# Output projections begun among softmax rounds, turned heads and tiles in PSUM, and another share of VectorE in a two-block network kernel

## The chip, the cores and the metric

The kernel runs on one core of one Trainium2 chip. The metric is the device time of one execution in microseconds (us), the median of three runs. The core has five engines with their own instruction streams: TensorE (PE, matmuls, with weight loads shown as PEld), VectorE (DVE), ScalarE (ACT), GpSimd (POOL) and SyncE (SP, which here only issues DMAs). They synchronise by semaphores.

## What is computed

A network of two blocks over 256 tokens of width 1024 (batch one), with 256 context tokens beside them in block one. All products are in float32.

- Block one, two layers: a SwiGLU feed-forward, a mixer, another SwiGLU feed-forward, each behind a modulated norm and added to the residual. The first mixer is a short convolution, the second grouped attention of 8 query and 2 key heads with rotary positions.
- Block two, two layers. In each: a mixer of two head groups (stick-breaking attention, and retention with rotary positions), cross-attention of 4 heads to 256 memory tokens, and an expert stage (PEER).

```python
def second_block(x, mem, ...):
    for l in range(DEPTH):
        x = x + head_group_mixer(rmsnorm(x, mix_norm[l]), w_in[l], sb_norm[l], ret_norm[l], w_out[l])
        x = x + memory_cross_attn(rmsnorm(x, xa_norm[l]), rmsnorm(mem, mem_norm[l]),
                                  xa_wq[l], xa_wkv[l], xa_wo[l])
        x = x + peer_ffn(rmsnorm(x, peer_norm[l]), peer_wq[l], peer_keys[l], peer_u[l], peer_v[l])
    return rmsnorm(x, final_norm)
```

The expert stage finds for each token and head the 16 best of 128 x 128 single-neuron experts, multiplies the token with their rows of `expert_u`, applies gelu and a softmax gate, and sums their rows of `expert_v`. The kernel computes the products with all rows, 128 units of `expert_u` and 128 of `expert_v` a layer, the weights of experts not chosen being zero.

## The kernel before

**Products and weights.** A float32 product is made of three matmuls (`product3`, L606 to L608) over operands split in a high part (fp32r) and a low remainder: low by high, high by high, high by low. The weights stream through the core in units of 128 x 1024 (512 KB). SyncE issues the DMA of a unit into one of four slots of `raw` (`issue`, L449); ScalarE copies it to `high` (L1277); VectorE (`low_parts`, L1765) or GpSimd (`low_part`, L567) subtracts to make `low`; TensorE waits for `low_ready` in `take` and multiplies. Before SyncE issues unit n it waits until `low` of unit n - 4 is made, which frees the slot of `raw`. SyncE's queue is one list: what stands behind that wait waits too.

**Who makes `low`.** VectorE makes it in block one. In block two GpSimd takes it over for the first units of a layer, up to the constant `UNITS_POOL` (L65): all of the mixer, cross-attention, the search and the units of `expert_u`, and the first units of `expert_v`. VectorE makes it for the rest.

**Output stage of the experts.** The activations of the 128 units (128 x 256 each) were written to DRAM (`acts_spill`). SyncE brings them back by pairs of units into `acts_in`, which holds two pairs (`acts_load`, L525 to L529), each load behind the issue of every second raw unit (L538 to L544). VectorE multiplies an activation with the gate weights in `weigh` (L2447): `weighed_hi`, `weighed`, and `weighed_lo` as their difference. TensorE's `output` (L1212) multiplies it with the unit, 12 matmuls of 512 columns that add up over all 128 units in four PSUM banks. VectorE's loop (L2462 to L2468) has in iteration j: wait until TensorE has used unit j, weigh unit j + 2, make `low` of unit j + 4.

**Attention.** `softmax_heads` (L802) runs rounds: scores (L798), exponent on ScalarE, values (L820), a flip of the sums (L810). In the last rounds there are no scores of a later head to compute beside the exponents. `out_tiles` (L762) is the output projection, eight tiles of eight k-steps, begun when the last head's result is split.

**Norms.** A tile of the residual is squared and the squares are added up by VectorE in `gather` (L1751). Where an operation of VectorE has both its inputs in SBUF, it and GpSimd's operations show up in the trace as taking turns.

**Mixer of block two.** The rotary turn of the retention heads is `q*cos + turn(q)*sin`; `turn(q)` is made by TensorE with the matrix `turn_ret` (L1045), the products and sums by VectorE (L2199, L2202, L2218). Between them TensorE makes the keys of the memory (`memory_keys`), the stick sums (L1060), and the retention scores. `scaled_tile` (L2148) evacuates a projected tile to `r_qk`. The memory's scaled tiles (`mem`, L2182) and the expert query's scaled tiles (`h2`, L2344) stand in SBUF, and their low parts are made from there.

## Time and profile before

| | us |
|---|---|
| median of three runs | 3621.69 |
| lowest and highest run | 3616.22, 3624.16 |
| the profiled execution's own time | 3620.47 |
| its span, first to last instruction | 3618.7 |
| TensorE busy | 3559.0 (98%) |
| VectorE busy | 2606.5 (72%) |
| ScalarE busy | 1585.3 (44%) |
| GpSimd busy | 1028.0 (28%) |

In the rows below a timeline line has the start, the duration, the engine with the line of the kernel, the operation, what it writes and reads, the shapes, and in brackets how long the engine stood idle before it and what ended that. Matmuls are pipelined, so that their pace is read from their starts and not from their durations. PE's L606, L607 and L608 are the three matmuls of a product. SPq is SyncE's DMA queue; its line shows the time of the issue and not of the transfer.

### The profile page before, as it was taken

To read this page: it belongs to the slowest core of one execution; us is meant where nothing else is said; L and a number is where in the kernel's file an instruction comes from. 1 tells how busy PE (TensorE), PEld (TensorE's weight loads), DVE (VectorE), ACT (ScalarE), POOL (GpSimd) and SP (SyncE) were. 2 spreads that over 40 slices of the span, in tenths; PEclk is the share of its full clock that TensorE was granted. 3 is DMA by queue.
4 is the path that set the end of the run, shared out by engine and by line. 5 is a ranking of instruction groups with operands and counts; after the bars stand their busy time and mean duration, and the time that the engine had idled before them with its cause. 6 is when DMAs were issued, how large, how long until landed. Compare 5 with 4: busy or idle time off the path is not lost.

```text
span 3618.7 us, 65624 instructions
## 1 busy us (share of the span) xinstructions
PE 3559.0 (98%) x22742; PEld 3266.2 (90%) x22742; DVE 2606.5 (72%) x4691; ACT 1585.3 (44%) x2204; POOL 1028.0 (28%) x436
## 2 busy tenths in 40 slices
PE   9999999999999999999999999999999999999999
PEld 7888888888888879998999999888889999998887
DVE  7868787777874566645479676888743697668887
ACT  3223323223322355456555555444465555554443
POOL 0000000000000000045688777000267687881000
PEclk9999999999999999999999999999999999999999
DMA  7555544554543324663467666777745476667776
GB/s 254 187 168 164 168 134 146 168 186 146 174 157 101 104 71 145 197 215 117 148 188 234 222 220 227 247 249 254 244 148 159 146 240 215 220 226 240 253 252 211
DMA packets 203269, 682.64 MB, mean 189 GB/s; under 512 B 22497, under 2 KB 24673, under 8 KB 193889
## 3 DMA queue, kind: packets, MB, share of 16 engines
q1 hardware_dynamic: 174162, 570.31, 48.9%
q10 hardware_dynamic: 28944, 110.11, 8.7%
q8 instruction: 107, 1.75, 0.2%
q14 instruction: 56, 0.46, 0.0%
HBM read 643.63 MB, written 36.70 MB: 188 GB/s over the span
## 4 chain that ended last, share of the span: by engine, by line
PE 83%; DVE 9%; issue 2%; POOL 2%; DMA 2%; ACT 1%; SPq 0%; DVEq 0%; POOLq 0%; ACTq 0%
PE bank L606 25%; PE bank L607 25%; PE bank L608 25%; POOL low L567 2%; PE bank L1193 2%; DVE low L1765 1%; PE bank L820 1%; DVE best_p L2320 1%; DVE top_i L2320 1%; DMA acts_in<-acts_spill 1%; PE bank L798 1%; DVE best L2316 1%; DVE sums L2385 0%; DVE sums L2388 0%; DVE choice L2391 0%
## 5 line engine op out<-in xcount | busy, mean ns | idle before, releaser
L567 POOL TENSOR_TENSOR low<-raw,high 128x1024 fp32r<-128x1024 f32 x432 | 1027.8, 2385 | 2246.4 <-DVE low L1765 1920.2
L1277 ACT ACTIVATE high<-raw 128x1024 fp32r<-128x1024 f32 x1040 | 1092.0, 1056 | 1230.0 <-PE bank L608 870.7
L606 PE MATMUL bank<-h_lo,high 128*128 128x256 f32 (+1 forms) x4080 | 1250.2, 306 | 9.3 <-DVE h_lo L1842 3.2
L607 PE MATMUL bank<-h_hi,high 128*128 128x256 f32 (+1 forms) x4080 | 1246.0, 305 | 0.0
L608 PE MATMUL bank<-h_hi,low 128*128 128x256 f32 (+1 forms) x4080 | 1246.0, 305 | 0.0
L606 PEld LDWEIGHTS bank<-h_lo,high 128*128 128x128 f32 x4080 | 779.7, 191 | 45.0 <-issue 5.3
L607 PEld LDWEIGHTS bank<-h_hi,high 128*128 128x128 f32 x4080 | 779.7, 191 | 32.7 <-issue 0.7
L608 PEld LDWEIGHTS bank<-h_hi,low 128*128 128x128 f32 x4080 | 779.8, 191 | 32.1
L1765 DVE TENSOR_TENSOR low<-raw,high 128x1024 fp32r<-128x1024 f32 x612 | 732.3, 1218 | 30.8 <-ACT high L1277 29.5
L606 PE MATMUL bank<-low,weighed_hi 128*128 128x512 f32 x1024 | 390.5, 381 | 6.2 <-DVE weighed_lo L1765 6.2
L607 PE MATMUL bank<-high,weighed_hi 128*128 128x512 f32 x1024 | 389.5, 380 | 0.0
L608 PE MATMUL bank<-high,weighed_lo 128*128 128x512 f32 x1024 | 389.2, 380 | 0.0
L1868 DVE CUSTOM_DVE_ANT_0 late_junk<-late_raw,cond_rows 128x1024 f32<-128x1024 f32 x256 | 313.1, 1223 | 6.5
L606 PE MATMUL bank<-up_lo,high 128*128 128x512 f32 (+1 forms) x768 | 273.2, 356 | 3.2 <-DVE low L1765 1.7
L607 PE MATMUL bank<-up_hi,high 128*128 128x512 f32 (+1 forms) x768 | 272.8, 355 | 0.0
L608 PE MATMUL bank<-up_hi,low 128*128 128x512 f32 (+1 forms) x768 | 272.8, 355 | 0.0
L1611 ACT ACTIVATE acts_out<-bank 128x256 f32<-128x256 f32 x256 | 98.4, 384 | 329.5 <-PE bank L608 329.4
L606 PEld LDWEIGHTS bank<-low,weighed_hi 128*128 128x128 f32 x1024 | 194.1, 190 | 36.8 <-DVE weighed_lo L1765 4.9
L608 PEld LDWEIGHTS bank<-high,weighed_lo 128*128 128x128 f32 x1024 | 194.4, 190 | 27.9
L607 PEld LDWEIGHTS bank<-high,weighed_hi 128*128 128x128 f32 x1024 | 194.4, 190 | 27.3
L2432 DVE TENSOR_TENSOR weight_of<-bank,weight_of 128x512 f32 x128 | 88.4, 691 | 152.5 <-ACT weight_of L1645 151.5
L1812 DVE SCALAR_TENSOR_TENSOR x<-bank,mod,x 128x256 f32<-128x256 f32 (+1 forms) x136 | 60.6, 480 | 166.0 <-PE bank L608 164.7
(337 smaller groups left out, 4607.8 us busy)
## 6 DMA issues: line engine op xcount, KB each, us to landing
raw<-in_experts SPq DMA_DIRECT2D x512, 512.0 KB, 3.4
raw<-in_w SPq DMA_DIRECT2D x176, 512.0 KB, 4.2
late_raw<-in_mod_late ACTq DMA_DIRECT2D x64, 1024.0 KB, 4.9
acts_spill<-acts_out ACTq DMA_DIRECT2D x128, 256.0 KB, 2.3
acts_in<-acts_spill SPq DMA_DIRECT2D x128, 256.0 KB, 3.6
raw<-in_w_in SPq DMA_DIRECT2D x56, 512.0 KB, 4.2
raw<-in_w SPq DMA_DIRECT2D x64, 384.0 KB, 3.2
raw<-in_w SPq DMA_DIRECT2D x64, 320.0 KB, 3.6
```

The source lines that it names most:

```text
L567: pool.tensor_tensor(low[:, col], raw[:, col], high[:, col].bitcast(f32), ALU.subtract)\
L606: pe.matmul(out, a[0], b[1], start=start, stop=False, **more)
L607: pe.matmul(out, a[0], b[0], start=False, stop=False, **more)
L608: return pe.matmul(out, a[1], b[0], start=False, stop=stop, **more)
L1193: mm = pe.matmul(out, hot_rows[:, 1 + g % 2, q, :], hot_gated[:, g % 2, q].rearrange("p a n -> p n a"), start=True, stop=True)
L1277: act.activation(high[:, slot * UNIT:(slot + 1) * UNIT], raw[:, slot * UNIT:(slot + 1) * UNIT], ACT.Copy)\
L1611: act.activation(by_halves(acts_out[:, j % 4, :]), unpaired(ps[j % 2][:, 0:TOK]), ACT.Gelu)\
L1765: return dve.tensor_tensor(lo, whole, hi.bitcast(f32), ALU.subtract)
L1812: ins = dve.scalar_tensor_tensor(out=out, in0=bank, scalar=mod[:, bass.ds(j * 2 + col, 1)], in1=old, op0=ALU.mult, op1=ALU.add)
L1868: dve.tensor_tensor_reduce(out=late_junk, in0=late_raw[:, (2 * slot + u) * UNIT:(2 * slot + u + 1) * UNIT], in1=cond_rows[:, stream, :], s ...
L2320: mark(dve.max_index(where(g)[:, lo], values(g)[:, lo], src(g)))
L2432: dve.tensor_tensor(out, sums[:, 1], out, ALU.add).then_inc(S["spread_copied"], 1)
```

## The change

- `UNITS_POOL` is three units smaller. GpSimd makes `low` up to unit 0 of the output stage; VectorE makes those of units 1 and 2 before its loop, and in iteration j of the loop that of unit j + 3 in place of j + 4, and one behind the loop. SyncE's program is unchanged.
- In axial attention and in cross-attention the first two tiles of the output projection are begun in pieces of 3 or 2 k-steps behind the last softmax rounds, in score banks (`first_tiles`, `first_out`); the code that adds them to the residual reads those banks.
- Where a projection follows a norm tile by tile (`to_sbuf` with `ready`, the expert query), the first two tiles are done up to k = 6 for both before k = 7 (`project_couple`).
- In the last residual before block two VectorE makes `low` ahead of the gained copy's low part, for seven of eight tiles.
- The first square of a norm of block two stands in PSUM.
- The `turn_ret` matmuls are gone: VectorE turns each retention tile as it evacuates it, with tables of cosine and signed sine that are multiplied with the norm's factor (`turned_tile`). Three of the memory's key tiles come ahead of the stick sums and two behind the retention scores, in other banks. GpSimd's pause ends with `stick_in` in place of `head_ready`.
- The memory's and the expert query's scaled tiles stand in PSUM, in halves of banks 6 and 7, and are made and lowered in pairs, with a wait between pairs.

```diff
-UNITS_POOL = UNITS_ROUTED + NK
+UNITS_POOL = UNITS_ROUTED + NK - (SLOTS - 1)
...
+        def scaled_tile_of(k):
+            return ps[6 + k % 2][:, k % 2 * TOK:(k % 2 + 1) * TOK]
...
+        def first_out(count):
+            return score_bank(count - 3), score_bank(count - 2)
...
-                pool.wait_ge(S["head_ready"], T["head_ready"].next(4))
+                pool.wait_ge(S["stick_in"], T["stick_in"].next(SBH))
                 for slot in range(SLOTS):
                     low_part(slot)
-                low_parts(UNITS_POOL - UNITS_H - SLOTS)
+                low_parts(UNITS_POOL - 1 - UNITS_H - SLOTS)
+                low_part(0)
...
+            def first_tiles(rhs, banks):
+
+                w, done = {}, {0: 0, 1: 0}
+
+                def part(o, n=KD):
+                    if o not in w:
+                        w[o] = take()
+                    tiles = range(done[o], min(done[o] + n, KD))
+                    done[o] = tiles.stop
+                    for k in tiles:
+                        mm = paired3(banks[o][:, 0:TOK], [part[:, k * P:(k + 1) * P] for part in w[o]], rhs(k), k == 0,
+                                     k == KD - 1)
+                    return mm
+                return part
...
+            def out_tiles(rhs, n, ready=None, gained=False, begun=None):
 
                 for o in range(KD):
                     wait("residual_added")
+                    if begun and o < 2:
+                        begun(o).then_inc(unit_used, 1)
+                        continue
                     if gained and o >= 2:
 
                         pe.wait_ge(S["split"], T["split"].value(o - 1))
                     project(ps[4 + o % 2][:, 0:n], rhs, ready=None if o else ready)
...
+            def project_couple(outs, rhs, ready):
+
+                w = [take() for _ in outs]
+
+                def tiles(n, ks):
+                    for k in ks:
+                        if n == 0:
+                            ready(k)
+                        mm = paired3(outs[n], [part[:, k * P:(k + 1) * P] for part in w[n]], rhs(k), k == 0, k == KD - 1)
+                    return mm
+
+                for n in range(len(outs)):
+                    tiles(n, range(KD - 1))
+                for n in range(len(outs)):
+                    tiles(n, (KD - 1,)).then_inc(unit_used, 1)
...
+                    for o, tiles in begin.get(n - count, ()):
+                        begun(o, tiles)
...
+            begun = first_tiles(pair(ao_hi, ao_lo), first_out(len(items)))
             softmax_heads(items, score, 2,
-                          lambda h, o, kt: av[:, kt, h // 4 * HD:(h // 4 + 1) * HD], 1, 512)
-            out_tiles(pair(ao_hi, ao_lo), TOK)
+                          lambda h, o, kt: av[:, kt, h // 4 * HD:(h // 4 + 1) * HD], 1, 512,
+                          begun, {-1: [(0, 3)], 0: [(0, 3)], 1: [(1, 3)], 2: [(1, 3)]})
+            out_tiles(pair(ao_hi, ao_lo), TOK, begun=begun)
...
-                wait("split", KD)
+                wait("tile_low", KD)
                 T["normed"].next(KD)
-                for c in range(4):
-                    pe.matmul(ps[4 + c][:, :], mix_const("turn_ret"), r_qk[:, 2 * c:2 * c + 2, :], start=True, stop=True)\
-                        .then_inc(S["head_turned"], 1)
+                for c in range(3):
+                    memory_keys(c, 4 + c)
...
-                wait("head_ready", 4)
                 for hd in range(RH):
                     q, k = r_qk[:, hd, :], r_qk[:, 4 + hd, :]
                     pe.matmul(ps[hd][:, 0:TOK], k[:, 0:P], q, start=True, stop=True)
                     pe.matmul(ps[hd][:, TOK:SPAN], k[:, P:TOK], q[:, P:TOK], start=True, stop=True)\
                         .then_inc(S["ret_scored"], 1)
+                memory_keys(3, 7)
+                keys_kept(2)
                 memory_keys(4, 6)
...
+                begun = first_tiles(pair(x_o_hi, x_o_lo), first_out(len(items)))
                 softmax_heads(items, score, 3,
-                              lambda hd, o, kt: x_v[:, kt, (2 * hd + o) * P:(2 * hd + o + 1) * P], 2, TOK)
-                out_tiles(pair(x_o_hi, x_o_lo), TOK, gained=True)
+                              lambda hd, o, kt: x_v[:, kt, (2 * hd + o) * P:(2 * hd + o + 1) * P], 2, TOK,
+                              begun, {-1: [(0, 2)], 0: [(0, 2)], 1: [(1, 2)], 2: [(1, 2), (0, 2)]})
+                out_tiles(pair(x_o_hi, x_o_lo), TOK, gained=True, begun=begun)
...
+                        if c == 0:
+                            project_couple([ps[n][:, 0:TOK] for n in range(2)], scaled_x, tile_scaled)
+                        elif c > 1:
+                            project(ps[c % 4][:, 0:TOK], scaled_x)
...
-                    old, new = [sq[:, 0, cols] if part is None or k == end else part for end in (1, KD - 2)]
+                    old = sq[:, 0, cols] if part is None else part
+                    new = sq[:, 0, cols] if part is None or k == KD - 2 else part
...
+                    if gained and o < KD - 1:
+                        low_parts(units)
                     if gained:
 
                         dve.wait_ge(S["residual_added"], T["residual_added"].value(o + 3))
                         lower_gained(o, x[:, o, :], gained, vecs2[:, o:o + 1])
-                    low_parts(units - (then is not None and o == KD - 1))
+                    if not gained or o == KD - 1:
+                        low_parts(units - (then is not None and o == KD - 1))
...
+                def turned_tile(c):
+
+
+                    bank, other = ps[c % 4], swapped[:, c % 2]
+                    wait("unit_used")
+                    for here, there in ((slice(0, 64), slice(64, P)), (slice(64, P), slice(0, 64))):
+                        mark(dve.tensor_tensor(by_halves(other[here, :]), unpaired(bank[there, 0:TOK]),
+                                               by_halves(inverse_sin[there, :]), ALU.mult))
+                    settle()
+                    mark(dve.tensor_tensor(unpaired(bank[:, 0:TOK]), unpaired(bank[:, 0:TOK]), by_halves(inverse_cos), ALU.mult))
+                    settle()
+                    dve.tensor_tensor(by_halves(r_qk[:, c, :]), unpaired(bank[:, 0:TOK]), by_halves(other), ALU.add)\
+                        .then_inc(S["evacuated"], 1)
...
+                for out, table in ((inverse_cos, cos_r), (inverse_sin, sin_r)):
+                    mark(dve.tensor_tensor(out, inverse_tile, table, ALU.mult))
+                settle()
                 for c in range(4):
-                    scaled_tile(r_qk[:, c, :], c)
+                    turned_tile(c)
...
+                for pair in range(0, KD, 2):
+                    for k in (pair, pair + 1):
+                        dve.scalar_tensor_tensor(out=scaled_tile_of(k), in0=mem_raw[:, k, :], scalar=layer_vecs[:, 24 + k:25 + k],
+                                                 in1=ps[7][:, 0:TOK], op0=ALU.mult, op1=ALU.mult).then_inc(S["scaled"], 1)
+                    for k in (pair, pair + 1):
+                        mem_low(k)
+                    wait("tile_low", 2)
...
-                    lower(h2_lo[:, k, :], h2[:, k, :], h2_hi[:, k, :]).then_inc(S["tile_low"], 1)
+                    lower(h2_lo[:, k, :], scaled_tile_of(k), h2_hi[:, k, :]).then_inc(S["tile_low"], 1)
...
                         tile_low(2 * c - 9)
+                        wait("tile_low", 2)
+                    for k in range(2 * c - 8, 2 * c - 6):
+                        dve.scalar_tensor_tensor(out=scaled_tile_of(k), in0=x2[:, k, :],
+                                                 scalar=layer_vecs[:, 32 + k:33 + k], in1=ps[7][:, 0:TOK],
+                                                 op0=ALU.mult, op1=ALU.mult).then_inc(S["scaled"], 1)
...
+                low_parts(SLOTS - 2)
                 with repeat(dve, NK // 4 - 1, all_t, {"unit_used": 4, "dve_step": 8, "high_ready": 4,
                                                       "acts_back0": 16, "acts_back1": 16}) as i:
                     for m in range(4):
                         wait("unit_used")
                         weigh(m + 2, i * 4 + (m + 2))
                         low_parts(1)
+                low_parts(1)
                 for m in range(2):
                     wait("unit_used")
                     weigh(m + 2, NK - 2 + m)
```

## Rows read from the trace of the kernel before

**Rows 1.** The page's head, its engines and its chain that ended last.
```profile
span 3618.7 us, 65624 instructions
PE 3559.0 (98%) x22742; PEld 3266.2 (90%) x22742; DVE 2606.5 (72%) x4691; ACT 1585.3 (44%) x2204; POOL 1028.0 (28%) x436
...
PE 83%; DVE 9%; issue 2%; POOL 2%; DMA 2%; ACT 1%; SPq 0%; DVEq 0%; POOLq 0%; ACTq 0%
```

**Rows 2.** Windows: stretch, length, busy PE to POOL, granted clock, DMA share, GB/s.
```profile
1340.00:1365.00 25.00, 22.25 (x151) 17.27 (x151) 13.15 (x40) 15.61 (x37) 0.00 (x0) 1.00 0.00 1
...
2252.00:2590.00 338.00, 335.31 (x1546) 291.52 (x1545) 297.62 (x510) 138.45 (x133) 4.11 (x2) 0.99 0.75 252
```

**Rows 3.** Timeline of PE in layer 0's output stage.
```profile
2365.74 0.38 PE L606 MATMUL bank<-low,weighed_hi 128*128 128x512 f32 x1
...
2373.51 0.38 PE L606 MATMUL bank<-low,weighed_hi 128*128 128x512 f32 x1
```

**Rows 4.** Timeline of DVE in the same stretch, 2366 to 2382 us.
```profile
2366.54 1.22 DVE L1765 TENSOR_TENSOR low<-raw,high 128x1024 fp32r<-128x1024 f32 x1
...
2373.28 0.43 DVE L2452 TENSOR_TENSOR weighed_hi<-acts_in,weight_of 128x256 fp32r<-128x256 f32 x1 [0.34 <-PE bank L608]
...
2379.23 0.43 DVE L2452 TENSOR_TENSOR weighed_hi<-acts_in,weight_of 128x256 fp32r<-128x256 f32 x1 [1.11 <-DMA acts_in<-acts_spill]
...
2380.37 1.22 DVE L1765 TENSOR_TENSOR low<-raw,high 128x1024 fp32r<-128x1024 f32 x1
```

**Rows 5.** SP's queue there; tile `acts_in`, layer 0, then layer 1's last line.
```profile
2368.57 0.33 SPq L529 DMA_DIRECT2D acts_in<-acts_spill  x1
...
2373.64 0.33 SPq L529 DMA_DIRECT2D acts_in<-acts_spill  x1
...
L529 SPq MOVE acts_in<-acts_spill x60: 29/29/29, 2264.5 to 2571.8; - x60
...
  DMA acts_in<-acts_spill: 10.2, 10
...
DMA to landing us min/median/max: 2.7/3.6/5.9
...
DMA to landing us min/median/max: 2.7/3.5/7.1
```

**Rows 6.** Timeline at the beginning of layer 0's output stage, DVE and PE.
```profile
2251.42 2.60 DVE L2452 TENSOR_TENSOR weighed_hi<-acts_in,weight_of 128x256 fp32r<-128x256 f32 x1
...
2257.02 0.48 PE L606 MATMUL bank<-low,weighed_hi 128*128 128x512 f32 x1 [2.02 <-DVE weighed_lo L1765]
```

**Rows 7.** Timeline of PE at the ends of axial attention and cross-attention.
```profile
1356.12 1.16 PE L820 MATMUL bank<-hot,av 128*128 128x128 f32 x8 [0.69 <-ACT hot L1375]
...
1362.54 0.38 PE L606 MATMUL bank<-ao_lo,high 128*128 128x256 f32 x1 [0.69 <-DVE ao_lo L1765]
...
1793.53 1.16 PE L820 MATMUL bank<-hot,x_v 128*128 128x128 f32 x8 [0.53 <-ACT hot L1375]
1795.62 0.38 PE L606 MATMUL bank<-x_o_lo,high 128*128 128x256 f32 x1 [0.93 <-DVE x_o_lo L1765]
```

**Rows 8.** Timeline of PE at the last residual of block one, and at a gather.
```profile
1553.34 0.35 PE L606 MATMUL bank<-up_lo,high 128*128 128x256 f32 x1 [1.11 <-DVE low L1765]
...
1570.92 0.35 PE L606 MATMUL bank<-h_lo,high 128*128 128x256 f32 x1 [1.27 <-issue]
...
1744.47 0.35 PE L606 MATMUL bank<-mixed_lo,high 128*128 128x256 f32 x1 [0.46 <-issue]
```

**Rows 9.** Timeline of the mixer of block two, layer 0: DVE, then PE.
```profile
1613.15 0.42 DVE L2151 TENSOR_TENSOR r_qk<-bank,hot 128x256 f32<-128x256 f32 x1 [2.26 <-PE bank L608]
...
1671.43 2.49 DVE L2218 TENSOR_TENSOR r_qk<-r_qk,turned 128x512 f32<-128x512 f32 x4
...
1657.82 5.29 PE L1045 MATMUL bank<-r_qk,tables_m 128*128 128x512 f32 x8
```

**Rows 10.** Timeline of the expert query, layer 0: DVE, then PE.
```profile
1843.75 3.98 DVE L1765 TENSOR_TENSOR h_lo<-h,h_hi 128x256 fp32r<-128x256 f32 x2
...
1848.12 0.33 PE L606 MATMUL bank<-low,p_q_hi 128*128 128x128 f32 x1 [1.92 <-DVE p_q_lo L1765]
```

More of the change, by code:

```diff
@@ L778, in to_sbuf @@
                     project_first([ps[u][:, 0:t] for u in range(4)], [rhs] * 4)
+                if ready:
+                    project_couple([ps[u][:, 0:t] for u in range(2)], rhs, ready)
                 for u in range(4 * fresh, n):
@@ L800, in scores, with softmax_heads @@
                 return score
-            def softmax_heads(items, score, scored, v, n_out, keys):
+            def softmax_heads(items, score, scored, v, n_out, keys, begun, begin):
                 key_tiles = keys // P
@@ L1522, in memory_values @@
                             .then_inc(S["evacuated"], 1)
-                for c in range(4):
-                    memory_keys(c, c)
+                for c in range(3):
+                    memory_keys(c, 4 + c)
                 for hd in range(SBH):
@@ L1843, in lower_gained, with add_last @@
                                          op0=ALU.mult, op1=ALU.subtract).then_inc(S["split"], 1)
-            def add_last(layer, sub, cols, streams, units, x=x1, sq=squares1, gained=None, then=None):
+            def add_last(layer, sub, cols, streams, units, x=x1, sq=squares1, gained=None, then=None, first=ps[4:6]):
                 for o in range(KD):
@@ L1851, in add_last @@
                     wait("unit_used", units)
-                    add_tile(o % 2, o, layer, sub, streams, x)
+                    add_tile(o % 2, o, layer, sub, streams, x, first if o < 2 else ps[4:6])
+                    if gained and o < KD - 1:
+                        low_parts(units)
                     if gained:
@@ L2121, in _ @@
             T["head_summed"].next(2)
-            add_last(1, 1, LAT, one, 1, then=(1, 2))
+            add_last(1, 1, LAT, one, 1, then=(1, 2), first=first_out(16))
             own_residual(KD)
@@ L2552, in constant_columns @@
     }
-    for name, half in (("turn_axial", 32), ("turn_ret", 64)):
-        turn = np.zeros((P, P))
-        for c in range(P):
-            if c // half % 2 == 0:
-                turn[c + half, c] = -1
-            else:
-                turn[c - half, c] = 1
-        one[name] = turn
+    half, turn = 32, np.zeros((P, P))
+    for c in range(P):
+        if c // half % 2 == 0:
+            turn[c + half, c] = -1
+        else:
+            turn[c - half, c] = 1
+    one["turn_axial"] = turn
     f = np.float32
@@ L2576, in constant_columns @@
             lay([one["turn_axial"], np.cos(axial), np.sin(axial)]),
-            lay([one[n] for n in MIX_CONSTS] + [np.cos(ret), np.sin(ret), decay.reshape(P, -1)]))
+            lay([one[n] for n in MIX_CONSTS] + [np.cos(ret), np.sin(ret) * np.where(i < 64, 1, -1)[:, None], decay.reshape(P, -1)]))
 def column_units(w):
```

77 lines of the change are left out of this document (28 added, 49 removed).

## The prediction

> **What bounds the kernel now.** I read the page first: its head and its chain [rows 1]. TensorE is busy for 98% of the span and carries 83% of the chain that ended last; the rest of the chain is VectorE, GpSimd and DMA in small shares. So the time is that of the matmuls plus the places where TensorE stands idle. Two kinds of change can move it: taking matmuls away or filling idle places, worth at most about 60 us (3618.7 − 3559.0), and making TensorE wait where it doesn't wait now. Then I read the windows of the output stage [rows 2]: there TensorE is busy for 335.31 of 338.00 us, and VectorE is busy too, for 297.62, so what that stage gives TensorE to wait for is decided by small margins. Third, the order of work inside that stage, in the timelines of TensorE, VectorE and SyncE's queue [rows 3 to 5]. Last, the idle places that the other edits aim at [rows 6 to 10].
>
> **The pace of the output stage.** TensorE's expert is 12 matmuls of 512 columns. From 2365.74 to 2373.51 [rows 3] 36 matmuls start, so 0.2158 us each, 2.59 us an expert and 5.18 us a pair. A pair matters, because SyncE loads the activations (`acts_in`) by pairs of experts, 256 KB at a time.
>
> **Part 1, the shares of GpSimd and VectorE (L65, L2460 to 2468).** UNITS_POOL falls by 3, so GpSimd stops at the first output unit, and VectorE takes units 1 and 2 ahead of its loop, then makes `low` of unit j+3 in iteration j where it made that of j+4. SyncE's program is as it was, and there lies the cost. In its loop SyncE issues raw unit 4i+9 only when `low` of unit 4i+5 exists, because that frees the raw slot, and behind it on the same queue stands `acts_load(2i+3)`. The same holds of raw 4i+11 and `acts_load(2i+4)`. Before, `low` of 4i+5 came in iteration 4i+1 and the load was used by the weighing of iteration 4i+4. After, it comes in iteration 4i+2, behind the weighing that used the load before. The load has lost one iteration of its three.
>
> What it had: `low` starts at 2366.54 and lasts 1.22, so ends at 2367.76; the activations are issued at 2368.57 [rows 5]; their use begins at 2373.28 [rows 4], 4.71 us later. The landing takes 3.6 us at the median in layer 0 and 3.5 in layer 1, between 2.7 and 5.9 or 7.1 [rows 5]. So it mostly hides, with about 1.1 us to spare. That the spare is so small is seen too: in layer 0 VectorE waited for this load 10 times, 10.2 us in all [rows 5]. One of these is in the timeline: issued at 2373.64, used at 2379.23, 5.59 us later, after 1.11 us of idle [rows 4, 5].
>
> What it has after: an iteration of 2.59 us less, 4.71 − 2.59 = 2.12 us, for a landing of 3.5. It can't hide, and since the next load is started by a `low` behind the weighing that waited for this one, the wait doesn't catch up; it closes a loop. Its length, from the start of one such weighing to the next: weighing to the end of `low` 2.36 us (2379.23 to 2380.37 + 1.22) [rows 4]; end of `low` to the issue of the activations 0.81 (2367.76 to 2368.57) [rows 4, 5]; a landing L; landing to weighing 0.1 (an estimate; the rows don't show it apart). That is 3.27 + L. With L = 3.5 a pair takes 6.77 us instead of 5.18: 1.59 us of idle TensorE a pair. The loop of SyncE has 60 such loads a layer [rows 5], so 120: +191 us. Bounds: L at the least seen, 2.7, gives 5.97, +0.79 a pair, +95 us; L = 3.3 (less traffic, since the raw units come slower too) +167; L = 3.9 (loads that now and then run long as in the ten above) 7.17 a pair, +239. I take 3.5, the median of the layer with less disturbance, as raw units still stand right ahead of each load.
>
> What the same edit gives back: where the stage begins GpSimd was still at work and VectorE's weighing took 2.60 us instead of 0.42, for which TensorE waited 2.02 us [rows 6]. With three units fewer GpSimd ends before that weighing, so about −2.1 a layer, −4.2; bound 0, if its last unit comes late enough to fall on it. The two `low` that VectorE makes there instead, 1.22 us each, lie beside the first expert of TensorE (2.59 us).
>
> **Part 2, projections begun among softmax rounds (L820, L762).** The last four rounds of axial attention each leave TensorE idle 0.69 us [rows 7] (one is shown of three before the projection, and the projection's first matmul with the fourth). Nine matmuls of 256 columns, at 0.108 us each (half of the 0.2158 for 512, an estimate), put 1.0 us into each of them, work that is due anyway. So −2.8 by the idle rows and up to −3.6 if the pipeline's start (0.2 a gap) is saved too; I take −3. In cross-attention three gaps of 0.53 and one of 0.93 [rows 7] a layer, 2.5 us, or about 3.1 with pipeline starts; tile 2 then waits sooner for the split of tile 0's gained copy, bound 0 to 0.8. I take −2.3 a layer, −4.6.
>
> **Part 3, couples and the reordered last residual (ffn(1,2), the query's first tiles).** In the last feed-forward of block one and behind it TensorE waits 1.11 us for a `low` of VectorE and 1.27 at the projection's beginning [rows 8], and some smaller times. With `low_parts` ahead of the gained copy, and seven tiles of k done for two outputs before the eighth is needed, most of this goes: −4.4 once for all of them (bounds −1, if the weights' DMA is what stands behind, and −5.5). At the first gather of a norm, which had two SBUF inputs and met GpSimd, TensorE idles 0.46 us plus its restart [rows 8], twice a layer: −2.4 in all, bounds −1.8 and 0.
>
> **Part 4, turned heads and memory's keys (L1045, L2195 to 2230).** The `turn_ret` matmuls take TensorE 5.29 us a layer [rows 9], of which I count 4.7, since the modelled end of the last of them overlaps the next start; they go. VectorE makes the rotation in four operations a tile instead of one of 0.42: it idled 2.26 us before each such tile [rows 9], so three further operations of about 0.4 are hidden. In return it loses the four additions of 2.49 us [rows 9] and the products with sine and cosine. With VectorE's work shorter, TensorE's stick sums come sooner and meet ScalarE's chain (`stick_arg`) without the two keys that stood between: a new wait that I bound between 0 and 1.8 us a layer and take at 1.3. Net −3.4 a layer, −6.8 (bounds −9.4 and 0).
>
> **Part 5, memory's and experts' tiles in PSUM.** VectorE's h_lo had two SBUF inputs; beside GpSimd two of them took 3.98 us, and TensorE waited 1.92 us for the query behind them [rows 10]. With one operand in PSUM they run beside GpSimd as the PSUM forms do (0.42 us for one with a bank [rows 9]); −2.1 with its restart, a layer: −4.2. The pairing waits (`tile_low` 2) hold VectorE for ScalarE's copies, with no TensorE work behind them that isn't due later; 0 to +0.5 each, taken at +0.4 in all.
>
> **The sum.** The gains are −4.2 −3 −4.6 −4.4 −2.4 −6.8 −4.2 + 0.4 = −29 us; the lost iteration +191. The profiled run took 3620.47 us, 1.8 more than its span and 1.2 below the median of 3621.69. 3620.5 + 191 − 29 = 3783.
>
> **Rivals.** (a) The load hides after all, because the issue of raw units isn't what holds SyncE, or loads come early enough by a path that I misread. Then only the gains stand: 3592, faster. For it: little; the spare of 1.1 us is measured, and an iteration is 2.59. Chance 0.09. (b) The landing shrinks: fewer raw units are in flight when the pair takes longer. L from 2.7 to 3.3 gives 3687 to 3759, slower still. The shortest of each layer took 2.7 [rows 5]; the median stands well over it with a raw unit ahead of the load in the queue, as it would still be. Chance 0.17. The Trainium skill, "DMA: Bandwidth & Descriptors", section "Anatomy of one DMA — SWDGE (gpsimd) path", fits a transfer as a fixed 2.0 us plus its bytes at 436 GB/s; by it 256 KB would land in 2.6 us (an estimate; these loads are on SyncE's queue, another path), and the sum would be 3675. The trace agrees only for its shortest landings. (c) The clock: TensorE, idle 1.6 us in each pair, falls from 2.4 to 1.2 GHz. A pair would then be 10.4 us, and the time about 3620.5 + 120 × 5.2 − 29 = 4215. Against it: among the softmax gaps of 0.69 us the granted clock was 1.00 [rows 2, 7]. Chance 0.03. The Trainium skill, "TensorE: Matmul & The Clock Gate", section "HAM oscillation — how this bites in real kernels", tells of kernels in which every wait for a DMA lets the clock fall; no row here shows it at gaps of this size. (d) That gains and loss cancel would want 29 / 120 = 0.24 us a pair, so L = 2.15, below any landing seen: 0.01.
>
> **How the numbers follow.** Forecast (L 3.3 to 3.9, with the bounds of the gains) 3755 to 3835, chance 0.70; (b) 0.17, (a) 0.09, (c) 0.03, same 0.01. The range takes in the forecast and (b) from 2.7 us on: 3690 to 3835. Faster 0.09, same 0.01, slower 0.90 (0.2% is about what a measurement of this kernel can tell from no change).
>
> **What would show it.** In the profile after: `weighed_hi` waits for `acts_in` in nearly all of 60 loads a layer, TensorE's L606 waits for `weighed_lo` some 1.6 us in every second expert, and the two output stages are about 95 us longer each; the L1045 group is gone, and every stage before the first output stage together is some 20 us shorter. I am wrong in the main step if `acts_in` is waited for no more often than ten times, or if the pairs stay at 5.2 us; wrong in its size if L isn't near 3.5.

## The result, and the profile after

The changed kernel took 3775.03 us (median of 5 runs, 3774.09 to 3779.23), the kernel before 3621.69 (5 runs beside it): a ratio of 1.0427, 95% interval 1.0413 to 1.0442. Forecast were 3783, so +162 us; measured are +153 by the medians and +155.6 by the spans of the profiled executions (3774.3 − 3618.7).

The page's head of the kernel after, its engines, and its chain [rows 1]:

```profile
span 3774.3 us, 65539 instructions
...
PE 3573.7 (95%) x22726; PEld 3250.6 (86%) x22726; DVE 2580.3 (68%) x4725; ACT 1581.7 (42%) x2204; POOL 1009.9 (27%) x430
...
PE 69%; DVE 12%; DMA 10%; issue 4%; POOL 2%; ACT 2%; SPq 1%; DVEq 0%; POOLq 0%; ACTq 0%
PE bank L613 21%; PE bank L614 20%; PE bank L615 20%; DMA acts_in<-acts_spill 9%; DVE low L1818 4%; POOL low L574 2%; PE bank L1242 2%; DVE weighed L2516 1%; SPq L461 1%; PE bank L864 1%; DVE best_p L2381 1%; DVE top_i L2381 1%; PE bank L842 1%; DVE best L2377 1%; ACT high L1326 0%
```

The same chain by lines, of the kernel before:

```profile
PE bank L606 25%; PE bank L607 25%; PE bank L608 25%; POOL low L567 2%; PE bank L1193 2%; DVE low L1765 1%; PE bank L820 1%; DVE best_p L2320 1%; DVE top_i L2320 1%; DMA acts_in<-acts_spill 1%; PE bank L798 1%; DVE best L2316 1%; DVE sums L2385 0%; DVE sums L2388 0%; DVE choice L2391 0%
```

A transfer that held 1% of the chain before, `acts_in<-acts_spill`, now holds 9%, and VectorE's `low` 4% in place of 1%. TensorE's share falls from 83 to 69%.

The windows of the two output stages, columns as in [rows 2], and for layer 0 the tile `acts_in` [rows 5]:

```profile
2230.00:2661.00 431.00, 349.76 (x1544) 287.08 (x1542) 291.30 (x510) 137.85 (x132) 0.00 (x0) 1.00 0.58 197
3334.00:3767.00 433.00, 353.77 (x1575) 291.44 (x1573) 288.92 (x508) 135.34 (x132) 0.00 (x0) 0.99 0.56 191
...
  DMA acts_in<-acts_spill: 95.4, 44
...
DMA to landing us min/median/max: 3.3/3.5/6.2
```

The stage of 338 us is one of 431 us with about the same number of matmuls, at the full clock in the mean (1.00 and 0.99 of 2.4 GHz), and with less DMA traffic (197 GB/s where it was 252). TensorE is idle for some 81 of 431 us. The landing has about the same median, 3.5 us where layer 0 had 3.6 [rows 5].

One turn of the loop, in the timelines of VectorE, of SyncE's queue and of TensorE [rows 3 to 5]:

```profile
2403.19 0.42 DVE L2516 TENSOR_TENSOR weighed_hi<-acts_in,weight_of 128x256 fp32r<-128x256 f32 x1 [2.04 <-DMA acts_in<-acts_spill]
...
2404.33 1.22 DVE L1818 TENSOR_TENSOR low<-raw,high 128x1024 fp32r<-128x1024 f32 x1
...
2410.03 0.42 DVE L2516 TENSOR_TENSOR weighed_hi<-acts_in,weight_of 128x256 fp32r<-128x256 f32 x1 [2.22 <-PE bank L615]
```
```profile
2405.72 0.33 SPq L461 DMA_DIRECT2D raw<-in_experts  x1
2406.36 0.33 SPq L536 DMA_DIRECT2D acts_in<-acts_spill  x1
```
```profile
2404.55 0.48 PE L613 MATMUL bank<-low,weighed_hi 128*128 128x512 f32 x1 [1.22 <-DVE weighed_lo L1818]
2411.37 0.48 PE L613 MATMUL bank<-low,weighed_hi 128*128 128x512 f32 x1 [1.39 <-DVE weighed_lo L1818]
```

Read it in time: weighing at 2403.19, `low` ends at 2405.55 (2.36 later), the raw unit is issued at 2405.72 and the activations behind it at 2406.36 (0.81 after `low`), and the next weighing of a pair starts at 2410.03, 3.67 after the issue. Together 6.84 us. TensorE's gaps are 6.82 apart. The bracket at 2410.03 names TensorE, which the trace infers. But the weighing of unit j + 2 waits only until TensorE has used unit j. Of the two units that TensorE computed from 2404.55 on, that is the first, used up 2.59 us before the second; a unit merely happened to end just ahead of the weighing. A landing of 3.5 us ends at 2409.86, also just ahead of it.

To see where the rest went I measured stretches between the same matmuls in each profile, in us. (Axial: from the sums of the query squares to the last matmul of the projection. Feed-forward: from there to the last down matmul of block one. First projection: to the first `sb_q` score. Mixer: to the first product of `stick` with the values. Cross: to the last `x_o` projection. Query: to the last `p_q` product. Output: first to last product with `weighed`.) The kernels of the experiments stand beside them, each by one profiled execution:

| kernel | axial | feed-forward | first projection | mixer, layers 0 and 1 | cross | query | output |
|---|---|---|---|---|---|---|---|
| before | 98.5 | 185.4 | 83.1 | 34.5, 33.2 | 130.7, 130.7 | 60.4, 57.1 | 336.8, 340.6 |
| after | 94.8 | 182.7 | 80.9 | 31.0, 31.1 | 127.1, 127.1 | 54.9, 54.9 | 430.2, 432.3 |
| before_share | 100.1 | 185.4 | 83.2 | 33.0, 33.2 | 130.7, 130.7 | 57.1, 60.4 | 432.8, 436.4 |
| lag_restored | 96.5 | 182.7 | 80.9 | 30.9, 31.1 | 127.1, 127.1 | 54.9, 54.9 | 332.1, 337.5 |
| share_undone | 94.8 | 182.7 | 81.0 | 31.3, 30.9 | 127.1, 127.1 | 54.9, 54.9 | 333.7, 338.3 |
| not_begun | 98.5 | 182.7 | 81.1 | 31.6, 31.2 | 129.3, 129.3 | 54.9, 54.9 | 332.3, 336.2 |
| query_sbuf | 96.5 | 182.7 | 80.9 | 30.8, 32.6 | 127.1, 127.1 | 55.8, 57.5 | 332.9, 336.7 |
| no_reorder | 94.8 | 185.3 | 83.6 | 30.8, 30.9 | 127.1, 127.1 | 54.9, 54.9 | 331.7, 335.8 |
| no_couples | 96.5 | 182.7 | 81.4 | 30.9, 31.2 | 127.2, 127.2 | 56.6, 54.9 | 333.4, 337.8 |
| both | 94.8 | 182.7 | 80.9 | 30.6, 30.7 | 127.1, 127.1 | 54.9, 54.9 | 332.4, 336.5 |

Some of these stretches differ with no edit to them, because the granted clock differs. In the axial stretch it stands at half, 1.2 GHz, for some us in every kernel, and for about twice as long in the four rows with 96.5 and 100.1. The means of the same 15 us, in not_begun and in lag_restored:

```profile
1310.00:1325.00 15.00, 15.00 (x111) 14.04 (x110) 4.21 (x7) 3.32 (x4) 0.00 (x0) 0.89 0.28 83
1310.00:1325.00 15.00, 15.00 (x99) 14.28 (x99) 3.60 (x6) 2.87 (x4) 0.00 (x0) 0.77 0.23 70
```

So 94.8 is to be held against 98.5 and 96.5 against 100.1. In the same way the mixer's 34.5, 32.6 and 31.6 and the query's 60.4, 57.5 and 56.6 each hold some us at a granted clock of 0.50.

The two output stages grew by 93.4 and 91.7 us, 185.1 together. Everything else shrank by 29.5. The search and the units of `expert_u` (query's end to the output's beginning) take 374.1 us in every kernel.

### The profile page after: what moved, and what is told of

The parts are those of the page before. It is cut to its first block, busy times and chain, and to the rows that moved or that the text cites. A ratio compares the mean times of both kernels' runs of the same rounds, so it can differ in the third digit from the quotient of the medians.

```text
span 3774.3 us, 65539 instructions
## 1 busy us (share of the span) xinstructions
PE 3573.7 (95%) x22726; PEld 3250.6 (86%) x22726; DVE 2580.3 (68%) x4725; ACT 1581.7 (42%) x2204; POOL 1009.9 (27%) x430
## 4 chain that ended last, share of the span: by engine, by line
PE 69%; DVE 12%; DMA 10%; issue 4%; POOL 2%; ACT 2%; SPq 1%; DVEq 0%; POOLq 0%; ACTq 0%
PE bank L613 21%; PE bank L614 20%; PE bank L615 20%; DMA acts_in<-acts_spill 9%; DVE low L1818 4%; POOL low L574 2%; PE bank L1242 2%; DVE weighed L2516 1%; SPq L461 1%; PE bank L864 1%; DVE best_p L2381 1%; DVE top_i L2381 1%; PE bank L842 1%; DVE best L2377 1%; ACT high L1326 0%
## 5 line engine op out<-in xcount | busy, mean ns | idle before, releaser
L574 POOL TENSOR_TENSOR low<-raw,high 128x1024 fp32r<-128x1024 f32 x426 | 1009.7, 2378 | 2319.5 <-ACT high L1326 2292.6
L613 PE MATMUL bank<-low,weighed_hi 128*128 128x512 f32 x1024 | 402.1, 393 | 160.5 <-DVE weighed_lo L1818 159.2
L2516 DVE TENSOR_TENSOR weighed_hi<-acts_in,weight_of 128x256 fp32r<-128x256 f32 x256 | 107.9, 421 | 271.7 <-DMA acts_in<-acts_spill 201.8
L1663 ACT ACTIVATE acts_out<-bank 128x256 f32<-128x256 f32 x256 | 98.5, 385 | 330.0 <-PE bank L615 329.9
```

What stands on the lines that cost most here:

```text
L574: pool.tensor_tensor(low[:, col], raw[:, col], high[:, col].bitcast(f32), ALU.subtract)\
L613: pe.matmul(out, a[0], b[1], start=start, stop=False, **more)
L1663: act.activation(by_halves(acts_out[:, j % 4, :]), unpaired(ps[j % 2][:, 0:TOK]), ACT.Gelu)\
L2516: mark(dve.tensor_tensor(out, acts_in[:, m % 4, :], weight_of[:, j, :], ALU.mult))
```

## The experiments

The theory: `low` one iteration later starts the load of the activations so late that weighing, `low`, issue and landing close a loop of 3.27 us plus the landing, longer than TensorE's pair of 5.18. The rivals: VectorE's three more units or the other parts make the stage longer; the bytes do; the later `low` itself, through raw units that come later, does.

**Part 1 alone, and the changed kernel without the lost iteration.** Before_share is the kernel before with this and no other edit:

```diff
-UNITS_POOL = UNITS_ROUTED + NK
+UNITS_POOL = UNITS_ROUTED + NK - (SLOTS - 1)
...
-                low_parts(UNITS_POOL - UNITS_H - SLOTS)
+                low_parts(UNITS_POOL - 1 - UNITS_H - SLOTS)
+                low_part(0)
...
+                low_parts(SLOTS - 2)
                 with repeat(dve, NK // 4 - 1, all_t, ...) as i:
...
+                low_parts(1)
```

> The kernel before with part 1 alone: UNITS_POOL three smaller, VectorE makes low of units 1 and 2 ahead of its loop and that of j+3 in iteration j. Theory: pairs of 6.7 to 6.8 us, output stages some 92 us longer each, 3621 + 185 = 3806 us, between 3795 and 3815. Rival (the loss needs the other parts, such as tiles in PSUM or the couples): within 10 us of 3621.

Measured: 3814.97 us, ratio to before 1.0535 (1.0518 to 1.0553), a pair of 6.81 us (median of the times between loads). The whole loss is in this one part, +193 us, at the upper edge of what I expected; its two output stages grew by 191.8.

Lag_restored is the changed kernel with GpSimd's smaller share, and VectorE one unit further ahead:

```diff
-                low_parts(SLOTS - 2)
+                low_parts(SLOTS - 1)
                 with repeat(dve, NK // 4 - 1, all_t, ...) as i:
...
-                low_parts(1)
```

> The changed kernel, in which VectorE makes low of units 1, 2 and 3 ahead of its loop, and in iteration j that of unit j+4 again; GpSimd's smaller share stays. Theory (the load of the activations lost one iteration of three, and a loop of 3.27 us plus the landing closed): pairs of 5.2 us again, few waits for acts_in, and 3775 - 185 = 3590 us, between 3585 and 3600. Rival (VectorE's three further units, or other parts of the change, make the output stages longer): pairs stay at 6.7 us, 3760 to 3780.

Measured: 3588.66 us, ratio 0.9913 (0.9897 to 0.9930). Of its stage, one window:

```profile
2235.00:2568.00 333.00, 332.93 (x1544) 290.45 (x1543) 295.80 (x510) 137.94 (x132) 0.00 (x0) 1.00 0.77 255
```

TensorE is busy for all but 0.07 us of it, with VectorE making the same further units. So neither VectorE's load nor any other part made the stage longer; 186 us hang on one iteration of lead.

**One iteration later still.** Low of unit j + 2 in iteration j:

```diff
-                low_parts(SLOTS - 2)
+                low_parts(SLOTS - 3)
                 with repeat(dve, NK // 4 - 1, all_t, ...) as i:
...
-                low_parts(1)
+                low_parts(2)
```

> The changed kernel with low of unit j+2 made in iteration j, one iteration later still. Theory (a closed loop through the low): from the weighing that waited for a load to the next one there are now two weighings with their low, 2.36 + 2.27, then 0.81, a landing of 3.5 and 0.1: 9.0 us a pair in place of 6.77, so 3590 + 120 x (9.04 - 5.18) = 4053 us, between 4030 and 4080. Rival (the lost iteration costs once, an amount of 1.6 us a pair for whatever reason): 3775 to 3800, or a further 1.6 us, 3960.

Measured: 4052.57 us (2 runs), 0.5 beside the expected value. A pair takes 9.04 us. VectorE's timeline and SyncE's, a turn of the longer loop:

```profile
2401.86 0.43 DVE L2516 TENSOR_TENSOR weighed_hi<-acts_in,weight_of 128x256 fp32r<-128x256 f32 x1 [4.54 <-DMA acts_in<-acts_spill]
...
2405.26 1.22 DVE L1818 TENSOR_TENSOR low<-raw,high 128x1024 fp32r<-128x1024 f32 x1
...
2410.72 0.43 DVE L2516 TENSOR_TENSOR weighed_hi<-acts_in,weight_of 128x256 fp32r<-128x256 f32 x1 [4.24 <-DMA acts_in<-acts_spill]
```
```profile
2407.18 0.33 SPq L536 DMA_DIRECT2D acts_in<-acts_spill  x1
```

The second `low` ends at 2406.48, the load is issued 0.70 later, used 3.54 after that. The loss is no fixed price of the edit: it grows with what stands in the loop.

**The load ahead of the raw unit.** The lag stays; only the order behind the same wait is turned:

```diff
                     for n in range(4):
-                        issue(io["experts"][i * 4 + (layer * 256 + (NK + 8 + n))])
                         if n % 2:
+                            sp.wait_ge(S["low_ready"], unit.value(1 - SLOTS))
                             acts_load(i * 2 + (3 + n // 2), 1 - n // 2)
+                        issue(io["experts"][i * 4 + (layer * 256 + (NK + 8 + n))])
```

> The changed kernel, in which SyncE waits for the same low as before, but then issues the activations first and the raw unit behind them. The lag stays. Theory: the loop is 2.36 to the end of low, about 0.2 to the issue in place of 0.81, 0.1, and a landing without a raw unit right ahead, 2.7 to 3.4 us: 5.36 to 6.06 a pair, so 3612 to 3697 us. Rival (the bytes of raw units and activations together are what the stage waits for): the same bytes in the same time, 3765 to 3785.

Measured: 3618.99 us (10 runs), ratio to before 0.9998 (0.9988 to 1.0007). A pair takes 5.41 us, and the landing is shorter:

```profile
2403.69 0.42 DVE L2515 TENSOR_TENSOR weighed_hi<-acts_in,weight_of 128x256 fp32r<-128x256 f32 x1 [0.79 <-DMA acts_in<-acts_spill]
...
2404.82 1.22 DVE L1817 TENSOR_TENSOR low<-raw,high 128x1024 fp32r<-128x1024 f32 x1
...
2409.16 0.42 DVE L2515 TENSOR_TENSOR weighed_hi<-acts_in,weight_of 128x256 fp32r<-128x256 f32 x1 [0.85 <-DMA acts_in<-acts_spill]
```
```profile
2406.32 0.33 SPq L536 DMA_DIRECT2D acts_in<-acts_spill  x1
...
  DMA acts_in<-acts_spill: 50.8, 60
DMA to landing us min/median/max: 2.6/2.7/5.7
```

2.35 to the end of `low`, 0.28 to the issue, 2.84 to the use: 5.47 us. All 60 loads of the layer are still waited for, each for little. The same bytes in another order are worth 156 us, so it wasn't the bytes. So of the 3.27 + 3.5 us of the changed kernel's loop, 0.5 + 0.8 came from the load's place behind the raw unit. Here the gains of the other parts and the rest of the loss cancel, and a mean of the whole kernel would show nothing.

**The load on what frees its buffer.** SyncE waits for the weighing itself and issues the load ahead of the even raw unit; VectorE's lag is the changed kernel's:

```diff
                     for n in range(4):
+                        if n % 2 == 0:
+                            sp.wait_ge(S["weighted"], weighted.next(2))
+                            acts_load(i * 2 + (3 + n // 2), 1 - n // 2)
                         issue(io["experts"][i * 4 + (layer * 256 + (NK + 8 + n))])
-                        if n % 2:
...
-                            acts_load(i * 2 + (3 + n // 2), 1 - n // 2)
-                sp.wait_ge(S["weighted"], weighted.next(NK - 6))
+                sp.wait_ge(S["weighted"], weighted.next(2))
```

> The changed kernel, in which SyncE's load waits for the weighing that frees its buffer and stands ahead of the even raw unit, so no longer behind the low of an odd one; the lag of VectorE's low stays. Theory: the load is issued two iterations and more ahead of its use, about 5.9 us for a landing of 3.5, and hides always: 3585 to 3595 us, with fewer waits for acts_in than the kernel before has. Rival (the later low itself, through the raw units that it frees later, holds the stage): above 3650.

Measured: 3587.37 us, ratio 0.9909 (0.9893 to 0.9926), the output stages 333.1 and 339.9 us. Two loads of layer 0 are waited for, where the kernel before had ten:

```profile
  DMA acts_in<-acts_spill: 3.9, 2
...
DMA to landing us min/median/max: 3.3/3.8/8.2
```

These loads land no sooner, so they gain by their lead and not by a shorter landing. By itself the late `low` costs nothing that these runs can tell; it cost because a load stood behind it in SyncE's queue that didn't need it.

**Half the load.** The loads of the loop bring 64 of 128 partitions:

```diff
-                    sp.dma_start(acts_in[:, 2 * slot:2 * slot + 2, :], acts_dram[pair]).then_inc(S[f"acts_back{slot}"], 16)
+                    sp.dma_start(acts_in[0:rows, 2 * slot:2 * slot + 2, :], acts_dram[pair][0:rows]).then_inc(S[f"acts_back{slot}"], 16)
...
-                            acts_load(i * 2 + (3 + n // 2), 1 - n // 2)
+                            acts_load(i * 2 + (3 + n // 2), 1 - n // 2, rows=P // 2)
```

> The changed kernel; in SyncE's loop each load of activations brings only the upper 64 of 128 partitions (128 KB in place of 256), so that the lower halves of the sums use activations of the first pairs. The lag stays. Theory: the pair is 3.27 us plus the landing, whatever that is; a landing of 2.9 to 3.2 us for half the bytes behind a raw unit gives pairs of 6.17 to 6.47 us and 3590 + 120 x (1.0 to 1.3) = 3709 to 3745 us. Rival (the pair's length is set by the raw units or by VectorE's iterations, not by this landing): pairs stay at 6.77 us, 3770 to 3780, whatever the landing.

Measured: 3796.63 us (2 runs). I expected a shorter landing, and that is where the expectation failed: 128 KB on 64 partitions landed in 3.6 us, as long as 256 KB on 128, and the issue took 0.49 in place of 0.33:

```profile
2406.62 0.49 SPq L536 DMA_DIRECT2D acts_in<-acts_spill  x1
...
DMA to landing us min/median/max: 3.3/3.6/4.8
```

The pair took 6.87 us, as 3.27 + 3.6 says, so the theory's relation holds, but the run doesn't separate it from the rival, which wanted an unchanged pair. That the pair's length follows what stands in the loop is shown by lag_longer and load_ahead_of_raw instead. Why half the bytes don't land sooner stays open; the 512 KB raw unit issued 0.53 us ahead of them is in both.

**The gains, one by one,** each against lag_restored. The medians can't tell a few us apart: the part of block one that no edit touches, up to the axial attention, took from 1284.8 to 1289.6 us in the profiles of these kernels. So the table of stretches decides, with the clock's part in it.

Share_undone undoes part 1 as a whole.

> The changed kernel with part 1 undone as a whole: GpSimd makes low up to unit 3 of the output stage, VectorE that of j+4 in iteration j. To be held against lag_restored (3588.7), which has the smaller share and the lag of before. Theory (what the smaller share gives is the wait of 2.02 us at the start of each output stage): 3589 + 4 = 3593. Second theory (the clock falls to half behind that wait, as the windows of the kernel before show 0.50 from 2259 to 2261 and 0.51 from 3277 to 3279, and costs again as much): 3589 + 8 = 3597. Rival (the share brings nothing): 3589.

Measured: 3590.57 us (5 runs), the output stages 672.0 us in sum where lag_restored has 669.6. The wait is there, with the full clock behind it:

```profile
2235.58 0.48 PE L612 MATMUL bank<-low,weighed_hi 128*128 128x512 f32 x1 [2.05 <-DVE weighed_lo L1817]
...
2230.00:2245.00 15.00, 12.95 (x65) 11.15 (x64) 13.65 (x21) 5.56 (x6) 4.68 (x2) 1.00 0.69 229
```

So 2.05 a layer, 4.1 in all, of which the stages show 2.4. Some may be taken back by more waits for `acts_in` in lag_restored (22 of them against 11); but the five kernels of the table that share lag_restored's output stage have from 667.5 to 671.1 us, so what the smaller share is worth stays open between 1 and 4.5 us. The second theory isn't borne out here: the clock stayed.

Query_sbuf puts the expert query's scaled tiles back into SBUF (`h2[:, k, :]` for `scaled_tile_of(k)` at its three places).

> lag_restored (3588.7) with the expert query's scaled tiles in SBUF again, in the same order and with the same waits; only where they stand is changed. Theory as predicted (VectorE's low parts take turns with GpSimd's operations, TensorE waits 2.1 us a layer): 3589 + 4 = 3593. Second theory (in layer 0 the clock falls behind that wait, 0.50 from 1850 to 1854 in the kernel before, and costs 3.3 more): 3589 + 7.5 = 3596. Rival (order and couples made the gain, not PSUM): 3589.

Measured: 3588.34 us (4 runs); the query's stretch 55.8 and 57.5 us where lag_restored has 54.9 twice, so 0.9 and 2.6. In layer 1 the granted clock fell to half:

```profile
2849.00:2851.00 2.00, 2.00 (x11) 2.00 (x11) 2.00 (x11) 1.49 (x2) 0.43 (x1) 0.50 0.46 172
```

In layer 0 it didn't, so 0.9 a layer is what PSUM is worth at the full clock, less than half of the 2.1 of the theory. VectorE's low parts still take 1.7 to 2.85 us for two, beside GpSimd, but in the new order TensorE waits less for them than before.

Not_begun gives `{}` for the two schedules of pieces.

> lag_restored (3588.7) in which no piece of an output projection is begun among the softmax rounds; the first two tiles are made whole behind them, in the same banks. Theory: the idle places of the last rounds come back, 3.6 us in axial attention and 2.3 to 2.9 in each cross-attention: 3589 + 8 to 9.5 = 3597 to 3598. Rival (the idle places are refilled by something else, or the pieces only shift work): within 3 us of 3589.

Measured: 3592.11 us (5 runs), 3.5 above lag_restored by the medians; by the stretches 3.7 in axial attention (98.5 against the 94.8 of the kernels with the same clock there) and 2.2 in each cross-attention, 8.1 in all, the lower end of the theory. The idle places are back, one in each last round:

```profile
1360.21 1.16 PE L864 MATMUL bank<-hot,av 128*128 128x128 f32 x8 [0.69 <-ACT hot L1425]
...
1366.63 0.38 PE L613 MATMUL bank<-ao_lo,high 128*128 128x256 f32 x1 [0.69 <-DVE ao_lo L1818]
```

No_reorder makes `low` behind the gained copy again in the last residual.

> lag_restored with VectorE's order of before in the last residual of block one (low behind the gained copy). Theory: the waits for low come back, 1.1 to 3.7 us between the residual of ffn(1,2) and the next layer's first projection, 3589 + 2 to 4. Rival (the couples made that gain): that stretch as in lag_restored, 182.7 us.

Measured: 3590.61 us (2 runs); the two stretches 185.3 and 83.6, where before has 185.4 and 83.1 and lag_restored 182.7 and 80.9. Without the order the whole gain there is gone:

```profile
1571.66 0.35 PE L613 MATMUL bank<-h_lo,high 128*128 128x256 f32 x1 [2.41 <-DVE low L1818]
```

No_couples makes the first two tiles one after the other.

> lag_restored in which the first two tiles of the tile-by-tile projections are made one after the other. Theory: 0.9 us comes back in the first projection of block two, and up to 2 us in each expert query, where PSUM alone gave back 0.9 and 2.6 of 2.2 to 5.5 us: 3589 + 1 to 5. Rival (they give nothing): each stretch as in lag_restored to 0.2 us.

Measured: 3590.29 us (2 runs); 0.5 in the first projection, 1.7 in the query of layer 0, nothing in that of layer 1. The 1.7 can't be put down to the couples: the granted clock was 0.50 from 1824 to 1827 there, and in lag_longer, which has the couples, it was 0.50 from 1824 to 1826, and the same stretch took 56.5 us. So the couples are worth 0.5 us once; in the query no gain of theirs is shown.

**Both repairs.** Both edits of the output stage, load_on_weighted's and lag_restored's, together:

> The changed kernel with the load on the weighing that frees its buffer, ahead of the even raw unit (as load_on_weighted), and with VectorE's lag of before (as lag_restored). Each alone gave 3587 to 3589. Theory (each takes the late load out of the way, so together nothing is left to gain but the last few waits for acts_in): 3584 to 3589. Rival (what the runs still wait for is the sum of both): below 3580.

Measured: 3583.81 us, ratio to before 0.9895 (0.9878 to 0.9911), by its median the fastest here, though 3 to 5 us are within what profiles of untouched code differ by, and its output stages (668.9 us in sum) are no shorter than lag_restored's (669.6). The loads land in 2.7 us and are waited for 2 times in layer 0:

```profile
  DMA acts_in<-acts_spill: 2.3, 2
...
DMA to landing us min/median/max: 2.5/2.7/7.0
```

So a load of 256 KB took 2.7 us where it isn't right behind a raw unit, and 3.5 behind one. The Trainium skill, "DMA: Bandwidth & Descriptors", section "Anatomy of one DMA — SWDGE (gpsimd) path", gives an estimate of 2.6 us for 256 KB (2.0 and the bytes at 436 GB/s, fitted on another path than SyncE's queue). The trace agrees with it for the loads that stand alone.

## Why the prediction was right

**The lost iteration (part 1).** Right in mechanism and size. Forecast were a pair of 6.77 us, 2.36 + 0.81 + 3.5 + 0.1; the median time between loads after is 6.77 in layer 0 and 6.76 in layer 1. The sum of the stage was +191 less 4.2 at its beginning, 186.8; measured 185.1. Landing to weighing, for which I put 0.1, is 0.14 in the trace. The value L = 3.5 was the right choice between the bounds: the raw unit right ahead of the load sets it, as load_ahead_of_raw shows (2.7 without), and less traffic didn't shorten it: it landed in 3.5 us at 197 GB/s. So my reason for the bound of 3.3, less traffic, isn't borne out.

**Rival (a)** fell: 93 waits for `acts_in` are labelled as such in both layers, 201.8 us, and more under TensorE's name. **Rival (b)** fell as a forecast, but its landing of 2.7 exists, in the kernel in which the load stands ahead. **Rival (c)** fell: gaps of 1.2 to 1.4 us in a pair left the clock at 1.00. It isn't empty, though: see the last section.

**The gains outside the stage.** Forecast were 25 us, measured 29.5. Of these, 0.4 stand ahead of the axial stretch, in code that no edit touches, and 4.7 (1.48 in a mixer, 3.26 in a query) are places where the granted clock was at half in the profiled execution of the kernel before, and not there in that of the kernel after. That leaves 24.4. The nearness to 25 is in part luck: one term was some 2.6 too large, and the others some 2 too small together. Term by term:

- Axial attention −3: measured −3.7. Cross-attention −2.3 a layer and a gather's −0.6 twice: −3.5, measured −3.6 a layer; not_begun gives 2.2 for the pieces.
- The last residual and the couples −4.4: measured 2.7 + 2.2 = −4.9, and no_reorder and no_couples show that it is the order, with 0.5 from the couples, which I had not told apart.
- Turned heads −3.4 a layer was the term that was mis-sized: about −2.1. The table has −3.5 in layer 0 and −2.1 in layer 1, but in layer 0 the kernel before made the `turn_ret` matmuls at half the clock, and just these are in [rows 9]. From the first of them to the next product it took 4.73 us there (from 1657.82), and 3.13 in layer 1:

```profile
1662.55 0.67 PE L606 MATMUL bank<-mem_lo,high 128*128 128x256 f32 x1
...
2680.68 3.70 PE L1045 MATMUL bank<-r_qk,tables_m 128*128 128x512 f32 x8
2683.81 0.67 PE L606 MATMUL bank<-mem_lo,high 128*128 128x256 f32 x1
...
1657.80:1661.00 3.20, 3.20 (x5) 1.51 (x5) 2.55 (x3) 3.17 (x4) 0.00 (x0) 0.50 0.65 189
2680.60:2683.80 3.20, 3.20 (x10) 1.45 (x9) 2.46 (x3) 3.17 (x4) 0.00 (x0) 1.00 0.67 205
```

  So of the 4.7 that I counted, 3.1 are there at the full clock. Before_share has the mixer of before, at the full clock in both layers, and takes 33.0 and 33.2 where the changed kernel takes 31.0 and 31.1. The new wait that I put at 1.3 is there; it was one of the longest of lag_restored's TensorE, 3.0 us in 2 times:

```profile
PE bank L1101 <- DVE stick L2286: 3.0, 2, 1.5
```

- The expert query −2.1 a layer: measured −5.5 in layer 0 and −2.2 in layer 1. The size is right where the clock plays no part, but query_sbuf shows only 0.9 of it as the gain of PSUM; the rest came with the new order, and no run takes it further apart. In layer 0 I had counted the wait of 1.92 us [rows 10] and not what followed it. Windows of the kernel before, behind that wait:

```profile
1848.00:1850.00 2.00, 1.88 (x12) 1.88 (x12) 2.00 (x4) 0.81 (x2) 2.00 (x1) 0.70 0.78 219
1850.00:1852.00 2.00, 2.00 (x11) 2.00 (x11) 2.00 (x9) 0.00 (x0) 0.01 (x1) 0.50 0.57 152
1852.00:1854.00 2.00, 2.00 (x11) 2.00 (x11) 1.96 (x14) 1.03 (x2) 0.00 (x0) 0.50 0.41 162
1854.00:1856.00 2.00, 2.00 (x13) 2.00 (x13) 1.43 (x11) 1.18 (x2) 0.75 (x1) 0.60 0.00 0
```

  The granted clock is at half, 1.2 GHz, for most of these 8 us, and that cost the other 3.3 us. In before_share it was the other layer that took 60.4 us, so in each of the two profiles the fall came in one layer of two with the same code.

**The start of the stage** −2.1 a layer: share_undone shows the wait, 2.05 us, and lag_restored doesn't have it, but the sums of its stages show a gain of 2.4 us in place of 4.2. In the changed kernel the loop hides it.

## What to carry to other kernels

When work is moved between engines, follow each semaphore that it feeds to the queues that wait on it: a DMA issue behind such a wait is delayed as much as the one that needs it. A prefetch whose issue hangs on work behind its own last use is a closed loop, and its length, not the engines' shares, is then the pace; the lead that it had (here 4.7 us for a landing of 3.5) is the number to read before changing an order. Let a load wait for what frees its buffer and for nothing else, and put it ahead of larger transfers.

## What the runs showed of the hardware

The same TensorE wait is followed by a halved clock in some places and not in others. In the kernel before, the query's wait of 1.92 us has 0.50 behind it in layer 0 (above) and 1.00 in layer 1:

```profile
2869.79 0.33 PE L606 MATMUL bank<-low,p_q_hi 128*128 128x128 f32 x1 [1.92 <-DVE p_q_lo L1765]
...
2868.00:2880.00 12.00, 10.21 (x91) 10.21 (x92) 11.96 (x57) 6.93 (x11) 8.49 (x5) 1.00 0.46 146
```

At the output stage's beginning 2.02 us had 0.50 behind them from 2259 to 2261 (before), and 2.05 had 1.00 (share_undone). In the kernel after, the waits of both output stages are 1.0 to 1.7 us in nearly all pairs, and the mean clock is 1.00 and 0.99. It fell there at the two longest waits only, to 0.59 from 2616 to 2620 and to 0.52 from 3719 to 3726:

```profile
2616.17 0.48 PE L613 MATMUL bank<-low,weighed_hi 128*128 128x512 f32 x1 [4.09 <-DVE weighed_lo L1818]
3720.45 0.79 PE L613 MATMUL bank<-low,weighed_hi 128*128 128x512 f32 x1 [5.45 <-DVE weighed_lo L1818]
```

In lag_longer, with a wait of 3.71 us in the pair shown, its mean was 0.87 over 300 us:

```profile
2404.27 0.79 PE L613 MATMUL bank<-low,weighed_hi 128*128 128x512 f32 x1 [3.71 <-DVE low L1818]
...
2300.00:2600.00 300.00, 216.72 (x797) 172.99 (x796) 150.15 (x264) 70.28 (x67) 0.00 (x0) 0.87 0.43 147
```

There it cost nothing that shows: the time came out at 4052.57 us, and the 4053 that I expected had no term for the clock. The loop's turn is the sum of VectorE's work, the issue and the landing, and TensorE isn't in it.
